# Three small orders of work in a two-network fp32 kernel: later shifts, branch sums partly on GpSimd, and mixed tiles rounded and split inside their stage

### Which function is being tuned?

```python
# first block, each layer (256 tokens, width 1024)
merged = (jax.nn.sigmoid(g_a) * (y_a @ w_br_a)
          + jax.nn.sigmoid(g_b) * (y_b @ w_br_b)
          + jax.nn.sigmoid(g_c) * (y_c @ w_br_c))
return merged @ w_out

# second block, each layer
def ada_norm(h, g, shift, scale):
    return rms_norm(h, g) * (1 + scale) + shift

def merge_branches(u, y_conv, y_mla, y_four, w_bg, b_bg, w_out):
    g = jax.nn.sigmoid(u @ w_bg + b_bg)
    g0, g1, g2 = jnp.split(g, N_BRANCH, axis=-1)
    return (g0 * y_conv + g1 * y_mla + g2 * y_four) @ w_out
```

### What does the change do?

1. `merge`: the first two gated products of a row tile are added by GpSimd (`merge_pairs`) and VectorE adds the third; the rows in `lg` alternate, and the rounding and the split of a sum move behind the first unit of the next tile (the last tile's stay at the end).
2. Seams: ScalarE shifts the tiles of step j at step j + 1, behind that step's weight rounding (`late_shifts`); the last tile is shifted at its own step as before.
3. `bm`: each sum is rounded and split at the first unit of the next tile, into rows that are free by then (`mixed`: rows 4 to 7 of `yhi`/`ylo`, and rows laid over `big2` and beyond). `bout` reads these; its first two units take seven of eight tiles one unit after the other and only the last one interleaved (late 8 becomes 1). The loops over `bm` on ScalarE and VectorE are unrolled.
4. GpSimd's loads of modulation weights beside `fup200` wait for the last unit of `bout0` where they waited for the first of `bout0c`, and its additions of squares for that seam come before them.

```diff
@@ -62,6 +62,8 @@
 
 ALTERNATE = 2
 
+MERGE_ROWS = 4
+
 CTX, LATENT, BOTH = (0, S), (S, 2 * S), (0, 2 * S)
 MIX = [[(j, CTX) for j in range(EARLY)] + [(j, LATENT) for j in range(EARLY)] + [(j, BOTH) for j in range(EARLY, 16)],
        [(j, LATENT) for j in (0, 1, 3, 4, 5, 6, 7, 8)] + [(0, CTX), (1, CTX), (2, BOTH)] +
@@ -351,6 +353,12 @@
         csquares = over("csquares", VCONV, [P, CT, T2], F32)
 
         yclo = [ylo[:, 8, :], yhi[:, 8, :], over("yclo2", BIG2 + 7, [P, T2], F32R)[:, :]]
+
+        sent = [(yhi[:, 4:8, :], ylo[:, 4:8, :]),
+                (over("sent_hi", BIG2 + 4, [P, 4, T2], F32R), over("sent_lo", BIG2 + 8, [P, 4, T2], F32R))]
+
+        def mixed(m, part):
+            return sent[m // 4][part][:, m % 4, :]
 
         spare = over("spare", YLO + 8, [P, T2], F32)
 
@@ -446,6 +454,7 @@
         s_chigh = sem("conv_high_ready")
         s_clow = sem("conv_low_ready")
         s_hbias = sem("half_bias_ready")
+        s_paired = sem("merge_pair_added")
 
         ring1 = [bbb[:, 4 * r:4 * r + 4, :] for r in range(2)]
         ring2 = [big2[:, 4:6, :], big2[:, 6:8, :], vt[:, 0:2, :], vt[:, 2:4, :]]
@@ -520,7 +529,7 @@
 
         @block.gpsimd
         def _(pool):
-            free = {"up00": ("merge0", 23), "up10": ("merge1", 23), "fup200": ("bout0c", 0)}
+            free = {"up00": ("merge0", 23), "up10": ("merge1", 23), "fup200": ("bout0", DT - 1)}
             rotations = {"fup102": 0, "fup112": 1}
             seams = {"fup102": (0, 1), "fup200": (0, 1), "fup202": (0, 1), "fup112": (1, 0)}
             added, squared = Tally(pool, s_add), Tally(pool, s_hsq)
@@ -553,9 +562,22 @@
                     else:
                         ins.then_inc(s_hsum, 1)
 
+            def merge_pairs(l):
+
+                for m in range(DT):
+                    at = MERGE_ROWS * (m % 2)
+                    pool.wait_ge(*after(U[f"merge{l}"] + 3 * m))
+                    pool.wait_ge(*after(U[f"merge{l}"] + 3 * m + 1))
+                    nc.gpsimd.tensor_tensor(lg[:, at, :], lg[:, at, :], lg[:, at + 1, :], ALU.add).then_inc(s_paired, 1)
+
             pool.wait_ge(s_used, SLOTS)
             pool.dma_start(cs[:, :, :], c_d.rearrange("p (s d) -> p s d", s=2)).then_inc(s_c, 16)
             for name, (first, per, _, _) in plan.ada.items():
+                if name in ("up00", "up10"):
+                    merge_pairs(int(name[2]))
+                if name == "fup200":
+                    for s in seams[name]:
+                        add_squares(s)
                 if name in free:
                     stage, j = free[name]
                     pool.wait_ge(*after(U[stage] + j))
@@ -596,7 +618,7 @@
                             load(r, i)
                 if name == "up02":
                     add_squares1()
-                for s in seams.get(name, ()):
+                for s in seams.get(name, ()) if name != "fup200" else ():
                     add_squares(s)
                 if name in rotations:
                     l = rotations[name]
@@ -779,6 +801,18 @@
                 cols = slice(s * S, (s + 1) * S)
                 sc.activation(uhi[:, m, cols], big1[:, m, cols], ACT.Identity,
                               bias=mods(l, 3 * which)[:, m, s:s + 1]).then_inc(s_hhigh, 1)
+
+            def late_shifts(l, which, s, tiles):
+
+                waiting = []
+
+                def then(j):
+                    while waiting:
+                        half_shift(l, which, s, waiting.pop(0))
+                    waiting.extend(tiles.get(j, ()))
+                    while DT - 1 in waiting:
+                        half_shift(l, which, s, waiting.pop(0))
+                return then
 
             def to_second(j):
 
@@ -847,19 +881,24 @@
                 for br in range(3):
                     gate_rows(0, br)
 
-                def evac_m(j, i):
-                    if j % 3 == 2:
-                        val.wait(1)
-                        sc.copy(x1hi[:, 4 * i + j // 3, :], lg[:, 3 + (j // 3) % 2, :]).then_inc(s_ahi, 1)
-                    if j in (4, 7, 10) and isinstance(i, int) and i == 0:
+                def merged(m):
+                    val.wait(1)
+                    sc.copy(x1hi[:, m, :], lg[:, MERGE_ROWS * (m % 2) + 3, :]).then_inc(s_ahi, 1)
+
+                def evac_m(j):
+                    if j % 3 == 0 and j:
+                        merged(j // 3 - 1)
+                    if j in (4, 7, 10):
                         gate_rows(1, (j - 4) // 3)
+                    if j == 23:
+                        merged(DT - 1)
                 um = U[f"merge{l}"]
                 for j in range(24):
                     if j < 23:
                         high(um + j + AHEAD + (j > 20))
                     if j == 20:
                         high(um + 21 + AHEAD)
-                    evac_m(j % 12, j // 12)
+                    evac_m(j)
                 norm1(f"out{l}", p1("ln1_g", l, DT), p1("ln1_b", l, DT))
                 for c, n in enumerate(CHUNKS):
                     if l == L - 1 and c == 1:
@@ -921,8 +960,8 @@
                         half_root(s, QT * s)
                         if silu:
                             sc.preload_act_table(ACT.Silu)
-                    for m in f.tiles.get(j, ()):
-                        half_shift(l, which, s, m)
+                    shifts(j)
+                shifts = late_shifts(l, which, s, f.tiles)
                 return then
 
             def seam(one_, other, s, l, which):
@@ -943,7 +982,7 @@
                 if l == 0 and f == "1":
                     hidden2("fup100c", 0, S, to_second)
                     stream(U["fdown100c"], 8, 4, lambda j, i: None,
-                           then=lambda j: [half_shift(0, 0, 1, m) for m in AT_CHANGE[j]])
+                           then=late_shifts(0, 0, 1, AT_CHANGE))
                     hidden2("fup100", S, T2)
                 elif before:
                     hidden2(up + "0c", 0, S, follow(l, which, 1, UP, before, True))
@@ -1125,10 +1164,16 @@
                         done(u3, j, i, 8)
                         sc.activation(pp[:, j // 2, c0:T2], bank(u3, j)[:, c0:T2], ACT.Sigmoid,
                                       bias=bg[:, bass.ds(br * DT + m, 1)]).then_inc(read(u3, j), 1)
-                stream(u3, 4 * DT, 8, evac_g2, ahead=True)
-                for m in range(DT):
+
+                def sent_high(m):
                     val.wait(1)
-                    sc.copy(uhi[:, m, c0:T2], big1[:, m, c0:T2]).then_inc(s_ahi, 1)
+                    sc.copy(mixed(m, 0)[:, c0:T2], big1[:, m, c0:T2]).then_inc(s_ahi, 1)
+                for j in range(4 * DT):
+                    high(u3 + j + AHEAD)
+                    if j and j % 4 == 0:
+                        sent_high(j // 4 - 1)
+                    evac_g2(j % 8, j // 8)
+                sent_high(DT - 1)
                 if last:
                     update(U["bout1"], S)
                     norm2(l, 2, S, U["bout1"])
@@ -1597,26 +1642,32 @@
                 attend1(l, BESIDE_UNITS)
                 u0 = U[f"merge{l}"]
 
-                def evac_m(j, i):
-                    br, m = j % 3, 4 * i + j // 3
-                    if j < 3:
-                        dve.wait_ge(s_gate, 6 * l + 3 * i + j + 1)
-                    done(u0, j, i, 12)
-                    ve.tensor_tensor(lg[:, br, :], gates[br][:, m, :], bank(u0, j)[:, 0:S],
+                def merged_rest(m):
+                    ahi.wait(1)
+                    rest(x1lo[:, m, :], lg[:, MERGE_ROWS * (m % 2) + 3, :], x1hi[:, m, :])
+
+                def evac_m(j):
+                    br, m = j % 3, j // 3
+                    at = MERGE_ROWS * (m % 2)
+                    if j % 12 < 3:
+                        dve.wait_ge(s_gate, 6 * l + 3 * (j // 12) + j % 12 + 1)
+                    done(u0, j, 0, 0)
+                    ve.tensor_tensor(lg[:, at + br, :], gates[br][:, m, :], bank(u0, j)[:, 0:S],
                                      ALU.mult).then_inc(read(u0, j), 1)
+                    if br == 0 and m:
+                        merged_rest(m - 1)
                     if br == 2:
-                        dve.wait_ge(*after_at(u0, j, i, 12))
-                        mg = lg[:, 3 + (j // 3) % 2, :]
-                        chained(ve.tensor_tensor(lg[:, 0, :], lg[:, 0, :], lg[:, 1, :], ALU.add))
-                        ve.tensor_tensor(mg, lg[:, 0, :], lg[:, 2, :], ALU.add).then_inc(s_val, 1)
+                        dve.wait_ge(*after(u0 + j))
+                        dve.wait_ge(s_paired, DT * l + m + 1)
+                        ve.tensor_tensor(lg[:, at + 3, :], lg[:, at, :], lg[:, at + 2, :], ALU.add).then_inc(s_val, 1)
                         if m == DT - 2:
                             low(u0 + 21 + AHEAD)
-                        ahi.wait(1)
-                        rest(x1lo[:, m, :], mg, x1hi[:, m, :])
+                        if m == DT - 1:
+                            merged_rest(m)
                 for j in range(24):
                     if j < 21:
```

(19 more changed lines are left out.)

### Where does the old version spend its time?

How to read it: one execution, slowest core, us unless ns; L and a number is a source line. 1 busy time by engine, 2 the same in 40 slices (tenths; PEclk the granted TensorE clock), 3 DMA queues, 4 the chain that set the end, 5 groups by cost and what they waited for, 6 DMA issues and landing times.

```text
span 2985.9 us, 59702 instructions
## 1 busy us (share of the span) xinstructions
PE 2891.6 (97%) x23648; PEld 2785.5 (93%) x23648; DVE 2051.6 (69%) x3323; ACT 1368.7 (46%) x2212; POOL 154.7 (5%) x222
## 2 busy tenths in 40 slices
PE   8999999999999999999999999999999999899998
PEld 8889999888999999998889999999999999779998
DVE  4658786658778778768764476867758667776655
ACT  5555445555546432354544354222542235555544
POOL 0000000000000001110000020000201002000000
PEclk9999999999999999999999999999999999999999
DMA  6436765435666666551212354545655445226464
GB/s 238 144 113 197 230 240 166 149 103 180 226 211 201 210 206 207 172 185 58 81 43 91 104 185 160 210 151 175 205 167 203 147 146 186 75 78 193 157 192 146
DMA packets 148053, 487.54 MB, mean 163 GB/s; under 512 B 16400, under 2 KB 25872, under 8 KB 147728
## 3 DMA queue, kind: packets, MB, share of 16 engines
q1 hardware_dynamic: 126688, 407.22, 41.7%
q0 software_dynamic: 21168, 77.60, 7.7%
HBM read 482.66 MB, written 1.05 MB: 162 GB/s over the span
## 4 chain that ended last, share of the span: by engine, by line
PE 86%; DVE 8%; ACT 3%; issue 1%; DMA 1%; POOL 0%; SPq 0%; ACTq 0%; DVEq 0%; POOLq 0%
PE bank L2065 24%; PE bank L2066 23%; PE bank L2067 23%; DVE wlo L1156 3%; PE bank L1983 2%; PE bank L1984 2%; PE bank L1985 2%; ACT whi L621 2%; DVE acc L1765 2%; PE aux L2292 1%; PE bank L2310 1%; DMA raw<-in_w_stream 1%; PE bank L2143 1%; PE aux L2299 1%; PE bank L2085 0%
## 5 line engine op out<-in xcount | busy, mean ns | idle before, releaser
L2065 PE MATMUL bank<-uhi,whi 128*128 128x256 f32 x4968 | 1395.4, 281 | 5.4 <-ACT vc L824 3.5
L2067 PE MATMUL bank<-uhi,wlo 128*128 128x256 f32 x4968 | 1379.7, 278 | 0.0
L2066 PE MATMUL bank<-ulo,whi 128*128 128x256 f32 x4968 | 1379.7, 278 | 0.0
L1156 DVE TENSOR_TENSOR wlo<-raw,whi 128x1024 fp32r<-128x1024 f32 (+4 forms) x850 | 950.8, 1120 | 370.2 <-ACT whi L621 362.5
L2065 PEld LDWEIGHTS bank<-uhi,whi 128*128 128x128 f32 x4968 | 934.8, 188 | 23.1 <-issue 18.4
L621 ACT CAST whi<-raw 128x1024 fp32r<-128x1024 f32 (+4 forms) x850 | 811.8, 961 | 286.6 <-PE bank L2067 186.3
L2066 PEld LDWEIGHTS bank<-ulo,whi 128*128 128x128 f32 x4968 | 934.0, 188 | 3.4 <-issue 3.1
L2067 PEld LDWEIGHTS bank<-uhi,wlo 128*128 128x128 f32 x4968 | 936.1, 188 | 0.0
L2065 PE MATMUL bank<-yhi,whi 128*128 128x256 f32 x1740 | 493.9, 284 | 15.6 <-DVE wlo L1156 7.9
L2066 PE MATMUL bank<-ylo,whi 128*128 128x256 f32 x1764 | 491.2, 278 | 0.0
L2067 PE MATMUL bank<-yhi,wlo 128*128 128x256 f32 x1740 | 484.5, 278 | 0.0
(11 more groups left out here) (299 smaller groups left out, 2939.6 us busy)
## 6 DMA issues: line engine op xcount, KB each, us to landing
raw<-in_w_stream SPq DMA_DIRECT2D x674, 512.0 KB, 3.8
big<-in_w_ada POOLq DMA_DIRECT2D x64, 512.0 KB, 3.9
vt<-in_w_ada POOLq DMA_DIRECT2D x51, 512.0 KB, 3.8
raw<-in_w_stream SPq DMA_DIRECT2D x80, 256.0 KB, 2.7
raw<-in_w_stream SPq DMA_DIRECT2D x48, 384.0 KB, 3.0
bbb<-in_w_ada POOLq DMA_DIRECT2D x29, 512.0 KB, 5.2
raw<-in_w_stream SPq DMA_DIRECT2D x32, 192.0 KB, 2.4
raw<-in_w_stream SPq DMA_DIRECT2D x16, 128.0 KB, 2.0
```

The lines of the kernel that those rows point to most:

```text
L1156: ve.tensor_tensor(wlo[:, u % SLOTS, 0:n], raw[:, u % SLOTS, 0:n], whi[:, u % SLOTS, 0:n].bitcast(F32), ALU.subtract).then_inc(s_low, 1)
L2065: te.matmul(out_, whi[:, u % SLOTS, w], hi(k)[:, cols], start=k == 0, stop=False)
L2066: te.matmul(out_, whi[:, u % SLOTS, w], lo(k)[:, cols], start=False, stop=False)
L2067: ins = te.matmul(out_, wlo[:, u % SLOTS, w], hi(k)[:, cols], start=False, stop=k == plan.kt[u] - 1)
```

### How long did it take before?

| | |
|---|---|
| time, median of 3 | 2986.7 us (2983.54 to 2991.34) |
| profiled execution | 2987.72 us, span 2985.9 us |
| TensorE matmul | 2891.6 us busy, 97% of the span |
| TensorE weight load | 2785.5 us busy, 93% |
| VectorE | 2051.6 us busy, 69% |
| ScalarE | 1368.7 us busy, 46% |
| GpSimd | 154.7 us busy, 5% |
| share of the chain that ended last | PE 86%, DVE 8%, ACT 3% |
| granted TensorE clock, mean | 0.987 |

### Faster or slower?

Faster: a run takes 1.2% less time than it did.

| | before | after |
|---|---|---|
| time, median | 2985.12 us (2976.81 to 2991.34, 4 runs) | 2947.92 us (2944.24 to 2956.75, 4 runs) |
| ratio | | 0.988, 95% interval 0.9855 to 0.9904 |
| profiled span | 2985.9 us | 2943.9 us |
| mean granted clock | 0.987 | 0.991 |

The change makes the kernel 1.2% faster: 0.012 x 2985 = 36 us (the medians differ by 37).

The account below looks back on a forecast made before the run. TensorE was taken to bound the kernel nearly everywhere (97% busy). Gains of 11 us at the second block's merging ends, 7 at the seams and 2 in the first block's merging made 20, taken as 19: 2968 us, range 2961 to 2977.

Parts of the forecast that it names:

- TensorE bounds the kernel, and only its waits and the slow clock behind them can be won: Whole kernel: TensorE is 97% busy, so the change wins only its waits where it acts and the slow clock behind them.
- The ends of the second block's merging stages, 5.5 us each: End of second block's merging: TensorE's 3.5 us standstill and half clock behind it go, 5.5 us per layer, 11 together.
- The two units that begin the output stage without the last tile: Behind second block's merging: 14 x 3 products at 0.107 us, 4.5 us, cover the last tile's sum, rounding and split.
- The seams, 7 us: Seams: shifting a step later opens the loop behind 10.3 us of TensorE's waits for split weights; 7 us counted.
- The first block's merging, 2 us: First block's merging: VectorE gives up one addition and a wait per tile; part of 10.0 us of waits, 2 us counted.
- One microsecond taken off for new waits for weight loads: Whole sum: some of the 20 us won turns into waits for weight loads, so 19 is taken.
- The moved modulation loads: GpSimd's moved loads: 24 other units lie before their use, so they cost nothing.
- The way to the other side, later last tiles and VectorE held by GpSimd: Seams and merging: TensorE's new waits eat the gain and 2 to 5 us more, 2990 us; slower by over 0.3%: 0.02.

### Why was the prediction wrong?

**The measured outcome and its main cause.** The kernel went from 2985.1 to 2947.9 us, ratio 0.988 (0.9855 to 0.9904), 36 us; 2968 us and a range of 2961 to 2977 had been predicted. The cause is the order of work on ScalarE and VectorE, which prepare TensorE's weights, and it has two forms. At the second block's seams and in the first block's merging, ScalarE stood at a value that VectorE had yet to make, and the rounding of weights that TensorE needs sooner stood behind that wait; with the two changed places the seams are 14.2 us shorter in the traces, and the first block's merging and the output behind it 9.3. At the ends of the second block's two branch-merging stages TensorE stood while the last sum was made and the first of eight tiles was rounded and split; with seven tiles done earlier that is worth 10.7. Each part alone made the kernel faster by an amount that fits, within wide intervals: later shifts at the seams 0.9939 (0.9908 to 0.997), tiles rounded and split inside the stage 0.9969 (0.9949 to 0.9989), the first block's merging 0.9969 (0.9942 to 0.9996). The product of the three is 0.988.

**TensorE bounds the kernel, and only its waits and the slow clock behind them can be won: right.** The stretches named above, 34 us of the gain, all had pauses before. Two stretches between seams that have no such pause took 298.06 and 23.00 us before and after. Where other stretches without a pause differ, as that from 286 to 385 us does by 3.7, TensorE's pace differed (last section), which the prediction did not know of.

**The ends of the second block's merging stages, 5.5 us each: right.** TensorE's pauses and the half clock behind them had been put at 11 us together; the traces show 5.9 and 4.8. With this part alone the ratio was 0.9969, 9.3 us less. The half clock behind the pause, 11 matmuls in 2 us where 20 are usual, is gone with it. The two units that begin the output stage without the last tile did cover its sum, rounding and split: TensorE is busy in each of the 2 us stretches there, at a granted clock of 1.00. A product took 0.113 us there and not the 0.107 that were reckoned with, so those units cover 4.8 us and not 4.5. The Trainium skill, in TensorE: Matmul & The Clock Gate, section What's actually happening, says that the array falls to half clock when it was idle and comes back with sustained work; the trace agrees, with 0.50 behind a pause of 3.7 us and 1.00 where there is none.

**The seams, 7 us: the mechanism was right, the term half its size.** The loop was named as it is: ScalarE waits for the normalised tile, so the weights are rounded late, so VectorE splits them late. But the prediction had 10.3 us of such waits in its hands and booked 7, without a reason for the difference; 9.2 of them lay at the seams. With the shifts alone one step later, all of these 9.2 us went. It also gave the seams no half clock: at one of them, near 1803 us, TensorE paused 2.24 us and then ran at 0.50, and that stretch became 4.1 us shorter, so 1.9 us of it were the clock. These two make 11.1 us, and 0.17 us that each of the seven waits hides (next paragraph) another 1.2; the shifts alone took 12 us out of the seams. The whole change took 14.2, part of which is pace (below). In five executions without the later shifts TensorE stood at all seven places for 0.9 us or more; in three with them the starts of neighbouring matmuls lie at most 0.31 us apart in the seams.

**The first block's merging, 2 us: wrong, and the reason named for it too.** The step was that VectorE gives up an addition and a wait per tile, and 2 us was a guess at what part of TensorE's waits lay there. Measured were 7.7 us in the two stages and 1.6 in the output stages behind them. With both additions left on VectorE, and only the rounding and the split of a sum one unit later, 7.2 of the 8.1 us that this part alone gained in the two stages remained; what VectorE gave up was worth 1 us at most. What counted was the loop of the seams over again: ScalarE stopped up to 2.84 us for the sum of a tile, with the rounding of the next unit's weights behind that in its order of work. It waits for the sums after the change too, 11.6 us in all in layer 0's merging where it had waited 16.1, but with one unit more rounded before each wait. The size could have been read as well: 6.7 of the 10.0 us of TensorE's waits for split weights lay in these two stages (3.5 and 3.2). And a wait row is short by what overlaps: a matmul counts as busy for 0.28 us while the next could start 0.11 us behind it, so each stall shows 0.17 us less than it costs, and a shorter one shows as nothing. Counted by starts of matmuls over 0.16 us apart, less 0.113 us each, the stalls of the two stages were 7.4 and 7.6 us before and 2.7 and 3.5 after. The Trainium skill, in Trainium Architecture — The Big Picture, section Inside one NeuronCore, says that each engine has its own instruction stream and that engines meet only through semaphores. The trace agrees and shows the price: ScalarE's wait of 2.84 us held the rounding that stood behind it.

**One microsecond taken off for new waits for weight loads: the waits came, their cost is not clear of scatter.** ScalarE's waits for weight tiles from HBM grew from 34.3 us in 27 waits to 40.9 in 35 over the whole run. TensorE's waits for split weights fell from 15.9 to 0.8 us in the seams and the first block's merging, and elsewhere were 5.3 us where they had been 4.5. The moved modulation loads cost nothing that shows: the 23 us stretch ahead of their use is as long as before.

**The way to the other side, later last tiles and VectorE held by GpSimd: did not come.** VectorE waited for GpSimd 1.5 us in all in layer 0's merging, in four pieces of at most 0.4, and TensorE did not. At the seams, where the last tiles were to come late, the starts of neighbouring matmuls lie at most 0.31 us apart after the change.

**The range.** Its lower end, 2961, rested on two terms that were too small, 7 for 14 and 2 for 9; with the measured sizes the sum is 34 us and the time 2951. The further 3 us down to 2948 are within what executions of one program differ by.

### What carries over to other kernels?

When one engine both prepares another's operands and takes part in a chain of values, look in its timeline for each wait that stands ahead of a preparation, and put the preparation first; here waits of 1 to 3 us made all late that stood behind them. Book what the wait rows of the bound engine show in the stretch concerned in full, add the half clock behind pauses, and count the stalls by the starts of matmuls, since the busy time of pipelined matmuls hid 0.17 us of each here. Where single executions differ by 10 us or more, compare stretch by stretch, not span by span.

### What did the runs show of the hardware that was not expected?

Long stretches of products of 256 columns ran at one of two paces, 113.3 or 117.8 ns per matmul, both with a granted clock of 1.00 and without a pause. The Trainium skill, in TensorE: Matmul & The Clock Gate, section Wait — 56ns, not 53.3ns?, gives the distance of back-to-back matmuls at full clock as columns by 2.4 GHz and 2.5 ns more; an estimate by it is 109.2 ns, and both measured paces lie above, so the measurement decides. A pace lasted for tens to hundreds of microseconds. In the kernel before, executed twice, 2800 to 2970 us held 1503 matmuls once and 1446 matmuls the other time, and in another kernel 286 to 456 us, with the same instructions, ran at 113.3 where it had run at 117.8; other stretches had the same pace in both executions of a program. One of these belongs to the outcome: layer 1's branch-merging stage of the second block, from its start to where the pause of 3.5 us had been, took 62.4 us in both executions of the kernel before and 64.4 in both of the change, with the same longest distance of 0.94 us between starts, a loss of 2 us beside the gains above. What sets the pace was not found.

Counted in blocks of 24 matmuls whose mean distance lies between 116.5 and 119 ns, each costing 24 x 4.46 ns, the slow pace took this of each profiled span:

| kernel | span | slow pace | span without it |
|---|---|---|---|
| before | 2985.9 | 25.2 | 2960.7 |
| before, again | 2994.5 | 33.4 | 2961.1 |
| the change | 2943.9 | 19.3 | 2924.6 |
| the change, again | 2956.7 | 27.8 | 2928.9 |
| shifts alone | 2981.6 | 37.9 | 2943.7 |
| mixed tiles alone | 2970.6 | 15.7 | 2954.9 |
| merging delayed, additions on VectorE | 2982.8 | 29.5 | 2953.3 |
| merging alone | 3003.5 | 43.5 | 2960.0 |

The two executions of one program differ by 9 and 13 us as they stand, and by 0.4 and 4 us without the slow pace: in these two pairs most of the difference is this. The means without it differ by 34 us, as the stretches do. It does not explain everything. Beside the 2960.9 us of the kernel before, the shifts alone, the mixed tiles alone and the delayed merging come out 17, 6 and 8 us shorter, where their own stretches gained 12, 11 and 7. The last row shows what else a single trace can hide: nearly all of the 9 us that merging gained were spent again in that execution, 4.3 of them at a seam where TensorE waited 3.5 us and ran at half clock behind it. The kernel before waited 1.6 us there, and the three executions with the later shifts have no such wait.
